# Mixer's first products: one pair of features per landed chunk, the second pair behind the loop; the turns of the constants and of the latent rows placed earlier

## The chip, the cores and the metric

The kernel runs on one core of a Trainium2 chip. The metric is the device time of one execution in microseconds (us), lower is better. The engines named below are TensorE (PE, with its weight loads as PEld), VectorE (DVE), ScalarE (ACT), GpSimd (POOL) and SyncE (SP, which here only issues DMAs). All data is f32.

## The reference, cut to what matters

Two transformer-like blocks follow each other on x of 256 tokens by 1024. The change touches the very beginning of the first block:

```python
h = rms_norm(x, g_mix)
proj = h @ w_in                      # 256 x 1024 by 1024 x 2208
c_q, c_kv, k_rope = proj[:, :256], proj[:, 256:384], proj[:, 384:416]   # "latent rows", 416 wide
feat = proj[:, 416:]                 # 14 x 128 features for the RWKV heads
q = rms_norm(c_q, g_cq) @ w_uq       # and k, v from rms_norm(c_kv, g_ckv): attention of the mixer
...
feat = feat + (prev - feat) * mu     # then r, k, v, w, a, g of the RWKV group
```

Attention and the RWKV recurrence follow, then the output product, a mixture of 32 small experts, and the whole second block.

## The kernel before, in words

The kernel is written in raw engine programs: each engine has its own list, and semaphores tie them. The order on each engine is the order of the code; nothing is rescheduled. Named steps (STEPS, lines 96 to 176) give each engine's semaphore values: `pe_f.raise_by(ins, "c 0")` raises the step by TensorE, `act.wait_ge(*pe_f("c 0"))` waits for it. The value of a name is its position in the list, so the list has to follow the program's order.

The mixer's start, in the order of work:

- SP loads x, g_mix, the eight chunks of w_in (`w_in_sb[:, k, :]`, 1104 KB each, one semaphore `ld_win[k]` each, L610), then w_uq, w_uk, w_uv.
- ACT, after its squares of x, issues 14 small loads of constant rows (`rows`, semaphore `ld_rows`, L949), and then ten "front" loads (L968 to L977: positions, g_qn, g_kn, w2, a2, g2, the two ln rows, and g_ffn into `gcol` last). They share one semaphore, `ld_front`.
- DVE normalises x (`xn`), TensorE turns it (L1326), DVE copies it out as `xT`.
- **The loop over the chunks** (L1330 to L1345): for chunk k, TensorE waits for `ld_win[k]`, does the latent rows of both token halves (`c`, two matmuls 128x416 into PSUM banks 0 and 1, L1337) and then the features of pairs 0 and 1 (`feat 0`, `feat 1`: four matmuls 128x256 into banks 4 to 7, L1343). A pair is 2 x 128 features. The sums over k end with the eighth chunk. An f32 matmul is two MATMUL records in the trace.
- Behind the loop TensorE waits for `ld_rows` and turns the constant rows to columns (`cols`, L1347), does the third pair (`features(2)`, 16 matmuls, L1352), then waits for the step `c normed` and turns the normalised latent rows (`c turned`, six transposes, L1385), then half of the fourth pair (`feature(3, 0)`), and with cT the products `qkv 0` (L1364 to L1367).
- **DVE's list** in this stretch: copy `cols` (L2363); wait for `ld_front`; cast the positions (L2366); 17 small operations for the rotary angles (L2368 to L2379); wait for ACT's `c squares`; two operations (`c var`, L2382 and L2383); wait for ACT's square root `c std` (L996); reciprocal and four scalings of c_sb (L2385 to L2388), which raise `c normed`; wait for `c turned`; three copies to cT (L2395); then the token mixing of pairs 0 to 2 (`mixed r` and one more, L2402 and L2403), and `rope(0)` from L2415, which waits for ACT's squares of `qkv 0`.
- **ACT's list**: copies of c (L981), squares of c (L984 to L988), c std (L996), sine (L997), copies of the pairs out of PSUM (`raw 0`, `raw 1`, `raw 2`, L1004), then the squares of `qkv 0` (L1009, L1010).
- **POOL** scales the router weights by a column of `cols` (L904) after its own loads; its next step waits for `qk 1`.
- SP's next load (w_o, L617) waits for `feat 5`, some 50 us later in the program; the loads of the experts' weights behind it wait for further steps of the mixer ("pv", "bonus", "y 3", "y gated 1"), and later ones for the use of the place that they overwrite.

Of the kernel before, what the change touches and what calls it, by code (L numbers as in the profile page):

```python
# [15 lines left out]
P = 128  # L16
D = 1024
S = 256
TT = S // P
KD = D // P  # L20
# [7 lines left out]
C_W = Q_RANK + KV_RANK + ROPE  # L28
# [39 lines left out]
NROWS = _at  # L68
# [9 lines left out]
class Steps:  # L78
# [12 lines left out]
    def __call__(self, name):  # L91
# [6 lines left out]
        "ident", "all",  # L98
    ],
    "pe_front": [  # L100
# [77 lines left out]
def build(nc, x, positions, g_mix, w_in, g_cq, w_uq, g_ckv, w_uk, w_uv, g_qn, g_kn, g_mla_out, rw_mu, rw_w0, rw_w2,  # L178
# [4 lines left out]
    with ExitStack() as ctx:  # L183
# [13 lines left out]
        xT = sb("xT", [P, KD, S])  # L197
        work = sb("work", [P, 14368])
        c_sb = sb("c_sb", [P, TT, C_W])
        ident = sb("ident", [P, P])  # L200
# [6 lines left out]
        rows = sb("rows", [P, P])  # L207
        cols = sb("cols", [P, NROWS])
# [6 lines left out]
        ps = ctx.enter_context(nc.psum_tensor("ps", [P, 8, 512], F32))  # L215
# [30 lines left out]
        w_in_sb = cut(ring, 0, KD, IN_W)  # L246
# [8 lines left out]
        feat = cut(work, 3600, NF, S)  # L255
# [56 lines left out]
        ld_x, ld_rows, ld_front, ld_gain = sem("ld_x"), sem("ld_rows"), sem("ld_front"), sem("ld_gain")  # L312
# [5 lines left out]
        pe_f, act_f, dve_f = steps("pe_front"), steps("act_front"), steps("dve_front")  # L318
# [107 lines left out]
        EARLY = 2  # L426
# [890 lines left out]
        def _(pe):  # L1317
            mm, turn_ = pe.matmul, pe.transpose
# [3 lines left out]
            for g in range(2):  # L1322
                for t in range(TT):
                    pe.wait_ge(*dve_f(f"xn {t}"))
                    for k in range(4):
                        ins = turn_(ps[:, 2 * t + g, k * P:(k + 1) * P],  # L1326
                                    by_chunk(xn[:, t, :])[:, 4 * g + k, :], ident[:, :])
                    pe_f.raise_by(ins, f"xT {t} {g}")

            for k in range(KD):  # L1330
                pe.wait_ge(ld_win[k], 16)
                if k % 4 == 0:
                    pe.wait_ge(*dve_f(f"xT 1 {k // 4}"))
                if k == 0:
                    pe.wait_ge(*dve_f("xT 0 1"))
                for t in range(TT):
                    ins = mm(ps[:, t, 0:C_W], xT[:, k, t * P:(t + 1) * P], w_in_sb[:, k, 0:C_W], start=(k == 0), stop=(k == KD - 1))  # L1337
                    if k == KD - 1:
                        pe_f.raise_by(ins, f"c {t}")
                for i in range(EARLY):  # L1340
                    for u in range(2):
                        f0 = C_W + (2 * i + u) * P
                        ins = mm(ps[:, 4 + 2 * i + u, 0:S], w_in_sb[:, k, f0:f0 + P], xT[:, k, :], start=(k == 0), stop=(k == KD - 1))  # L1343
                    if k == KD - 1:
                        pe_f.raise_by(ins, f"feat {i}")  # L1345
            pe.wait_ge(ld_rows, 16 * 14)
            pe_f.raise_by(turn_(ps[:, 3, 0:NROWS], rows[0:NROWS, :], ident[0:NROWS, 0:NROWS]), "cols")  # L1347

            def feature(i, u):
                f0 = C_W + (2 * i + u) * P  # L1350
# [6 lines left out]
            def features(i):  # L1357
                for u in range(2):
                    feature(i, u)
# [16 lines left out]
                        ins = turn_(ps[0:QK, 4 + g, a * P:(a + 1) * P], qk[:, t, 4 * g + a, :], ident[:, :])  # L1376
                    pe_f.raise_by(ins, f"qkT {4 * t + g}")

            features(2)
            pe.wait_ge(*dve_f("c normed"))  # L1380
            pe.wait_ge(*act_f("c 1"))
            for t in range(TT):
                for j in range(3):
                    at = (j % 2) * S + t * P
                    ins = turn_(ps[:, j // 2, at:at + P], c_sb[:, t, j * P:(j + 1) * P], ident[:, :])  # L1385
            pe_f.raise_by(ins, "c turned")
            pe.wait_ge(*act_f("raw 0"))
            feature(3, 0)
            pe.wait_ge(ld_uq, 48)
# [18 lines left out]
            for j in range(J):  # L1408
                ins = mm(ps[0:2 * J, 3, 0:S], head_sums[:, j, :], tmp_f[:, j, :], start=(j == 0), stop=(j == J - 1))
# [4 lines left out]
            for j in range(J):  # L1414
                ins = mm(ps[:, 2 + j // 2, (j % 2) * S:(j % 2 + 1) * S], head_spread[0:2 * J, j, :], kk_n[0:2 * J, :], start=True, stop=True)
# [26 lines left out]
            for h in range(H):  # L1442
                for b in range(2):
                    i = 2 * h + b
# [1769 lines left out]
```

## Time and profile before

| What | Value |
|---|---|
| time, median of 3 runs | 1850.13 us (1850.08 to 1850.28) |
| the profiled execution's own time | 1853.81 us |
| its span in the trace | 1852.1 us |
| PE busy / PEld / DVE / ACT / POOL | 1729.8 / 918.3 / 444.1 / 198.7 / 42.2 us |
| mean granted clock of TensorE | 0.973 of full speed |
| chain of waits, share of the span | PE 79%, DMA 12%, DVE 5% |
| DMA | 548.22 MB, 296 GB/s on average |

The page is read as follows. Busy is the sum of an engine's instructions. The chain of waits is followed back from the last instruction: at each step to what released it. "Idle before" is the time in which the engine stood before an instruction. The granted clock is the share of 2.4 GHz that TensorE was given: 1.00 is 2.4 GHz, 0.50 is 1.2 GHz. The profiled execution took 1.7 us more than its span and 3.7 us more than the median of the runs.

### The profile page before, as it was taken

What the parts mean: (1) busy time and instruction counts of PE and PEld (TensorE: products, weight loads), DVE (VectorE), ACT (ScalarE), POOL (GpSimd) and SP (SyncE); (2) the same over time, 40 slices, a digit from 0 to 9 for tenths busy, and PEclk for the clock granted to TensorE, in tenths of its full rate; (3) what the DMA queues carried; (4) which work ended last, traced back from release to release, by engine and by line L of the source; (5) the groups of instructions that cost most, each with busy time, mean ns of one, the idle gap of its engine ahead of it and who ended that gap; (6) DMA issues with size and microseconds to landing.
All of it is one profiled execution on the core that took longest, in us unless ns stands there. A gap on an engine that the chain in (4) does not pass through costs nothing.

```text
span 1852.1 us, 21628 instructions
## 1 busy us (share of the span) xinstructions
PE 1729.8 (93%) x9470; PEld 918.3 (50%) x9470; DVE 444.1 (24%) x768; ACT 198.7 (11%) x334; POOL 42.2 (2%) x126
## 2 busy tenths in 40 slices
PE   7988987676999999999999999999999999999988
PEld 5778664343764444548563334354333334444443
DVE  2766532111732000037340010110101001100003
ACT  1342021111121000010210000000000000000011
POOL 5002000000000000000000000000000000000000
PEclk9978999888999999999989999999999999999999
DMA  7031469999764332352388999999999999999991
GB/s 277 4 151 57 174 254 421 422 422 409 285 238 182 136 136 68 139 213 66 141 314 324 410 416 410 417 397 410 417 409 418 409 417 397 411 412 414 408 393 41
DMA packets 136507, 548.22 MB, mean 296 GB/s; under 512 B 7585, under 2 KB 12818, under 8 KB 109282
## 3 DMA queue, kind: packets, MB, share of 16 engines
q1 hardware_dynamic: 133280, 540.67, 73.9%
q0 software_dynamic: 1664, 5.05, 0.7%
q10 hardware_dynamic: 1474, 1.19, 0.3%
q8 instruction: 71, 1.16, 0.3%
q14 instruction: 18, 0.15, 0.0%
HBM read 543.51 MB, written 1.05 MB: 294 GB/s over the span
## 4 chain that ended last, share of the span: by engine, by line
PE 79%; DMA 12%; DVE 5%; ACT 1%; SPq 1%; issue 1%; DVEq 0%; ACTq 0%
PE ps L2096 14%; PE ps L2103 10%; PE ps L2137 7%; DMA ring<-in_w_down 7%; DMA ring<-in_exp_w 5%; PE ps L2145 5%; PE ps L1804 5%; PE ps L1979 4%; PE ps L1953 4%; PE ps L1994 4%; PE ps L1851 3%; PE ps L1743 2%; PE ps L1515 2%; PE ps L1923 1%; PE ps L1891 1%; PE ps L1634 1%
## 5 line engine op out<-in xcount | busy, mean ns | idle before, releaser
L2096 PE MATMUL ps<-ring,xT 128*128 128x512 f32 x592 | 258.4, 594 | 3.2 <-DMA ring<-in_exp_w 2.5
L2103 PE MATMUL ps<-ring,xT 128*64 128x512 f32 (+3 forms) x1312 | 193.4, 480 | 3.1 <-DMA ring<-in_exp_w 3.1
L2096 PEld LDWEIGHTS ps<-ring,xT 128*128 128x128 f32 x592 | 111.3, 190 | 144.5 <-issue 139.3
L2137 PE MATMUL ps<-ring,work 128*128 128x512 f32 x320 | 144.9, 611 | 8.1 <-DMA ring<-in_exp_w 4.7
L3044 DVE TENSOR_TENSOR work<-work,ps 128x512 f32<-128x512 f32 (+3 forms) x32 | 38.3, 1197 | 474.4 <-PE ps L2096 339.8
L2103 PEld LDWEIGHTS ps<-ring,xT 128*64 128x64 f32 (+1 forms) x1312 | 73.5, 127 | 115.1 <-issue 97.4
L2137 PEld LDWEIGHTS ps<-ring,work 128*128 128x128 f32 x320 | 61.6, 195 | 87.6 <-issue 84.4
L1258 ACT ACTIVATE work<-ps 128x512 f32<-128x512 f32 (+3 forms) x32 | 21.1, 660 | 719.4 <-PE ps L2096 402.7
L2145 PE MATMUL ps<-ring,work 128*64 128x512 f32 (+1 forms) x576 | 96.2, 523 | 1.9 <-DVE work L3054 1.9
L1804 PE MATMUL ps<-xT,ring 128*128 128x256 f32 x384 | 83.5, 380 | 0.0
L1953 PE MATMUL ps<-ring,work 128*128 128x512 f32 x176 | 77.6, 593 | 0.6 <-DVE work L2909 0.6
L1979 PE MATMUL ps<-ring,xT 128*128 128x512 f32 (+1 forms) x192 | 77.6, 557 | 0.3 <-ACT xT L1157 0.3
L1804 PEld LDWEIGHTS ps<-xT,ring 128*128 128x128 f32 x384 | 72.8, 190 | 9.9
L1721 PE MATMUL ps<-ring,work 128*32 128x256 f32 x944 | 59.5, 405 | 19.4 <-DMA ring<-in_w_up 18.3
L1994 PE MATMUL ps<-ring,xT 128*128 128x512 f32 (+1 forms) x192 | 77.6, 557 | 0.0
L3054 DVE COPY work<-ps 128x512 f32<-128x512 f32 (+3 forms) x32 | 24.6, 770 | 208.8 <-PE ps L2116 159.0
L1743 PE MATMUL ps<-ring,work 128*32 128x512 f32 x256 | 39.6, 772 | 23.5 <-DMA ring<-in_w_down 21.9
L2145 PEld LDWEIGHTS ps<-ring,work 128*64 128x64 f32 (+1 forms) x576 | 32.5, 128 | 58.0 <-issue 51.0
L2851 DVE SCALAR_TENSOR_TENSOR work<-work,c_sb 128x256 f32<-128x256 f32 x120 | 58.2, 485 | 4.3
L1979 PEld LDWEIGHTS ps<-ring,xT 128*128 128x128 f32 x192 | 36.4, 190 | 40.0 <-issue 38.7
L1851 PE MATMUL ps<-ring,work 128*128 128x512 f32 x128 | 55.9, 592 | 0.0
L1721 PEld LDWEIGHTS ps<-ring,work 128*32 128x32 f32 x944 | 31.8, 117 | 44.8 <-DMA ring<-in_w_up 16.7
(537 smaller groups left out, 1690.7 us busy)
## 6 DMA issues: line engine op xcount, KB each, us to landing
ring<-in_exp_w SPq DMA_DIRECT2D x147, 2048.0 KB, 23.6
work<-in_exp_w SPq DMA_DIRECT2D x21, 2048.0 KB, 23.6
ring<-in_w_down SPq DMA_DIRECT2D x32, 1024.0 KB, 18.2
ring<-in_w_up SPq DMA_DIRECT2D x31, 1024.0 KB, 20.2
ring<-in_dense_w SPq DMA_DIRECT2D x15, 2048.0 KB, 8.0
ring<-in_w_gate SPq DMA_DIRECT2D x28, 1024.0 KB, 17.1
ring<-in_w_in SPq DMA_DIRECT2D x6, 2048.0 KB, 14.3
ring<-in_w_in SPq DMA_DIRECT2D x8, 1104.0 KB, 15.3
```

The lines of the kernel that those rows point to most:

```text
L1721: ins = mm(ps[32 * j:32 * j + 32, 2, n * F1:(n + 1) * F1], xg[:, k, 32 * j:32 * j + 32], half_place(4 * n + j, it)[:, k * F1:(k + 1) * F1] ...
L1743: ins = mm(ps[32 * j:32 * j + 32, 4 + n, :], hT[:, c, 32 * j:32 * j + 32], w, start=(c == 0), stop=(c == 1), tile_position=(0, 32 * j))
L1804: ins = mm(ps[:, bank, half * S:(half + 1) * S], w[:, k, i * P:(i + 1) * P], xT[:, k, :], start=(k == 0), stop=(k == KD - 1))
L1851: ins = mm(ps[:, 4 + 2 * t + n, :], mT[:, 4 * a + k, t * P:(t + 1) * P], wo[a][:, k, n * 512:(n + 1) * 512], start=(a == 0 and k == 0), st ...
L1953: ins = mm(ps[:, 4 + 2 * t + n, :], hT[:, c, :], w[:, c, n * 512:(n + 1) * 512], start=(u == 0 and c == 0), stop=(u == len(UD) - 1 and c = ...
L1979: ins = mm(ps[:, t, 0:UD[u]], xT[:, k, t * P:(t + 1) * P], chunked(place(n1), UD[u])[:, k, :], start=(k == 0), stop=(k == KD - 1))
L1994: ins = mm(ps[:, 2, 0:UD[u]], xT[:, k, t * P:(t + 1) * P], chunked(place(n3), UD[u])[:, k, :], start=(k == 0), stop=(k == KD - 1))
L2096: ins = mm(ps[:, bank + b, :], slots_k(m, k), w[:, i, b * 512:(b + 1) * 512], start=start, stop=stop)
L2103: ins = mm(ps[n * j:n * (j + 1), bank, 0:c], slots_k(m, k), columns, start=start, stop=stop, tile_position=(0, n * j))
L2137: ins = mm(ps[:, 4 + b, :], turned[:, 4 * a + c, :], w[:, c, b * 512:(b + 1) * 512], start=(first and c == 0), stop=(final and c == 3))
L2145: ins = mm(ps[n * j:n * (j + 1), 5 + m, 0:y], turned[:, at % per, n * (at // per):n * (at // per + 1)], w[:, c, col:col + y], start=(first ...
L2851: ins = stt(yv[:, j, :], vp[:, j, tap:tap + S], cw[:, tap, j:j + 1], yv[:, j, :], ALU.mult, ALU.add)
```

## The change

TensorE's list alone changes; the names in STEPS move with it.

1. In the loop over the chunks only the first pair is computed beside the latent rows (two matmuls 128x256 in place of four).
2. The second pair (`feat 1`, 16 matmuls) runs behind the loop, over all eight chunks.
3. The turn of the constant rows (`cols`), with its wait for `ld_rows`, stands behind chunk 5 instead of behind the loop.
4. The turn of the latent rows (`c turned`), with its waits for `c normed` and `c 1`, stands ahead of `features(2)` instead of behind it.

```diff
     "pe_front": [
-        "xT 0 0", "xT 1 0", "xT 0 1", "xT 1 1", "c 0", "c 1", "feat 0", "feat 1", "cols", "feat 2", "c turned", "qkv 0",
+        "xT 0 0", "xT 1 0", "xT 0 1", "xT 1 1", "cols", "c 0", "c 1", "feat 0", "feat 1", "c turned", "feat 2", "qkv 0",
...
+            def early_feature(i, k):
+
+                for u in range(2):
+                    f0 = C_W + (2 * i + u) * P
+                    ins = mm(ps[:, 4 + 2 * i + u, 0:S], w_in_sb[:, k, f0:f0 + P], xT[:, k, :], start=(k == 0), stop=(k == KD - 1))
+                if k == KD - 1:
+                    pe_f.raise_by(ins, f"feat {i}")
+
             for k in range(KD):
                 pe.wait_ge(ld_win[k], 16)
...
-                for i in range(EARLY):
-                    for u in range(2):
-                        f0 = C_W + (2 * i + u) * P
-                        ins = mm(ps[:, 4 + 2 * i + u, 0:S], w_in_sb[:, k, f0:f0 + P], xT[:, k, :], start=(k == 0), stop=(k == KD - 1))
-                    if k == KD - 1:
-                        pe_f.raise_by(ins, f"feat {i}")
-            pe.wait_ge(ld_rows, 16 * 14)
-            pe_f.raise_by(turn_(ps[:, 3, 0:NROWS], rows[0:NROWS, :], ident[0:NROWS, 0:NROWS]), "cols")
+                early_feature(0, k)
+                if k == 5:
+                    pe.wait_ge(ld_rows, 16 * 14)
+                    pe_f.raise_by(turn_(ps[:, 3, 0:NROWS], rows[0:NROWS, :], ident[0:NROWS, 0:NROWS]), "cols")
+            for k in range(KD):
+                early_feature(1, k)
...
-            features(2)
             pe.wait_ge(*dve_f("c normed"))
             pe.wait_ge(*act_f("c 1"))
...
             pe_f.raise_by(ins, "c turned")
+            features(2)
             pe.wait_ge(*act_f("raw 0"))
```

TensorE's list before, from the eighth chunk to the turn of the latent rows; `ring` is where w_in lies, `dve_front` and `act_front` are the semaphores of DVE's and ACT's named steps:

```order
L1337 MATMUL ps<-ring,xT 128x416 [waits ld_win_7]
L1337 MATMUL ps<-ring,xT 128x416
L1343 MATMUL ps<-xT,ring 128x256 x4
L1347 MATMUL ps<-ident,rows 128x81 [waits ld_rows]
L1352 MATMUL ps<-xT,ring 128x256 x16
L1385 MATMUL ps<-ident,c_sb 128x128 [waits act_front,dve_front]
L1385 MATMUL ps<-ident,c_sb 128x128 x5
```

And now, from the end of chunk 5 to the fourth pair (lines behind the loop have moved by 5 or 6):

```order
L1334 MATMUL ps<-xT,ring 128x256 x2
L1351 MATMUL ps<-ident,rows 128x81 [waits ld_rows]
L1345 MATMUL ps<-ring,xT 128x416 [waits ld_win_6]
L1345 MATMUL ps<-ring,xT 128x416
L1334 MATMUL ps<-xT,ring 128x256 x2
L1345 MATMUL ps<-ring,xT 128x416 [waits ld_win_7]
L1345 MATMUL ps<-ring,xT 128x416
L1334 MATMUL ps<-xT,ring 128x256 x18
L1390 MATMUL ps<-ident,c_sb 128x128 [waits act_front,dve_front]
L1390 MATMUL ps<-ident,c_sb 128x128 x5
L1358 MATMUL ps<-xT,ring 128x256 x16
```

What stands between the last latent product and the latent turn is 18 matmuls 128x256 now, where it was four, one transpose and 16; the 16 of `features(2)` stand behind the turn.

DVE's list has the same operations in the same order. Before, at the place where it takes the columns:

```order
L2363 COPY cols<-ps 128x81 [waits pe_front,dve_front]
L2366 CAST small<-pos_i 128x2 [waits ld_front,dve_front]
L2368 TENSOR_TENSOR small<-small 128x32 [waits consts,dve_step]
L2371 TENSOR_SCALAR small<-small 128x32 [waits dve_step]
L2372 TENSOR_SCALAR small<-small 128x32 [waits dve_step]
```

Now:

```order
L2369 COPY cols<-ps 128x81 [waits pe_front,dve_front]
L2372 CAST small<-pos_i 128x2 [waits ld_front,dve_front]
L2374 TENSOR_TENSOR small<-small 128x32 [waits consts,dve_step]
L2377 TENSOR_SCALAR small<-small 128x32 [waits dve_step]
L2378 TENSOR_SCALAR small<-small 128x32 [waits dve_step]
```

Nothing moved here but the line numbers: the wait for the front loads still stands between the columns and the angles.

## Rows read from the trace of the kernel before

**Rows 1.** Chain of waits, 37:53 us; columns: start us, us, what.

```profile
37.67 1.40 PE ps L1337 x4
39.07 1.73 PE ps L1343 x8
40.80 0.09 PE ps L1347
...
41.25 0.18 DVE small L2366
...
47.93 0.87 PE ps L1385 x6
48.80 3.46 PE ps L1352 x16
52.26 2.58 PE ps L1364 x8
```

**Rows 2.** The same chain, 67:79 us.

```profile
67.76 10.37 PE ps L1352 x48
...
78.16 0.61 ACT work L1004
```

**Rows 3.** Timeline of PE, start of the loop; start us, us, engine, line, operation.

```profile
14.92 2.29 PE L1337 MATMUL ps<-ring,xT 128*128 128x416 f32 x4
```

**Rows 4.** DMA issues: queue, operation, count, KB each, us from issue to landing.

```profile
ring<-in_w_in SPq DMA_DIRECT2D x1, 1104.0 KB, 23.0
...
pos_i<-in_positions ACTq DMA_DIRECT2D x2, 0.5 KB, 10.5
...
rtr<-in_router_w POOLq DMA_DIRECT2D x1, 32.0 KB, 8.4
...
gcol<-in_g_ffn ACTq DMA_DIRECT2D x1, 4.0 KB, 20.8
```

**Rows 5.** Timelines of SP, ACT and POOL: the issues of those loads.

```profile
2.18 4.78 SPq L610 DMA_DIRECT2D ring<-in_w_in  x8
...
13.51 0.85 ACTq L977 DMA_DIRECT2D pos_i<-in_positions  x2
...
18.25 0.92 ACTq L977 DMA_DIRECT2D gcol<-in_g_ffn  x1
...
30.16 0.90 POOL L901 DMA_DIRECT2D rtr<-in_router_w  x1
41.37 0.73 POOL L904 TENSOR_TENSOR rtr<-rtr,cols 128x320 f32<-128x320 f32 x1 [10.31 <-DVE cols L2363]
```

**Rows 6.** Timelines of DVE and ACT, 38:59 us; in brackets idle before, and releaser.

```profile
41.45 0.69 DVE L2368 TENSOR_TENSOR small<-small 128x32 f32<-128x32 f32 x1
42.18 0.18 DVE L2371 TENSOR_SCALAR small<-small 128x32 f32<-128x32 f32 x1
...
58.14 0.95 DVE L2415 TENSOR_REDUCE small<-work 128x8 f32<-128x768 f32 x1 [1.83 <-ACT work L1010]
...
41.53 0.19 ACT L988 ACTIVATION_READ_ACCUMULATOR work<-c_sb 128x1 f32 x1
```

**Rows 7.** Timeline of PE: L1743 undisturbed, and behind two long stops.

```profile
263.17 3.64 PE L1743 MATMUL ps<-ring,work 128*32 128x512 f32 x32 [0.52 <-DVE work L2771]
...
310.60 6.61 PE L1743 MATMUL ps<-ring,work 128*32 128x512 f32 x32 [4.90 <-DMA ring<-in_w_down]
...
429.96 4.96 PE L1743 MATMUL ps<-ring,work 128*32 128x512 f32 x32 [4.91 <-DMA ring<-in_w_down]
```

**Rows 8.** Timeline of PE: a group behind a short stop.

```profile
87.06 2.97 PE L1415 MATMUL ps<-st,ring 8*128 8x256 f32 x8 [2.23 <-DVE st L2457]
```

**Rows 9.** Stretches: length, busy us of PE, PEld, DVE, ACT, POOL, granted clock, DMA share, GB/s.

```profile
90.00:100.00 10.00, 10.00 (x27) 7.43 (x27) 4.29 (x6) 1.90 (x4) 0.00 (x0) 0.59 0.01 2
...
310.00:317.00 7.00, 6.40 (x32) 1.59 (x32) 0.00 (x0) 0.00 (x0) 0.00 (x0) 0.53 1.03 424
...
350.00:400.00 50.00, 33.14 (x343) 17.34 (x341) 10.11 (x14) 6.40 (x8) 0.00 (x0) 0.92 1.01 422
```

## The prediction

> **What bounds the kernel now.** I read the chain of waits first, because the change touches only the first 60 us and its worth is what the chain says there. The chain runs on TensorE through the loop over the chunks: 1.40 us for the latent rows and 1.73 us for two pairs of features per chunk, 3.13 together, with the turn of the constant rows at 40.80 [rows 1]. From 41.25 on the chain names DVE's angles and ACT's root, then the turn of the latent rows at 47.93 [rows 1]. That looks like 7 us which an earlier turn of the constants could shorten. It is not so: TensorE was not idle meanwhile. It did the third pair (`features(2)`), which by the same 0.865 us for a pair and a chunk (1.73 / 2) is 8 x 0.865 = 6.92 us, from 40.89 to 47.81, so it stood 0.12 us before the turn. The two routes are nearly even, and TensorE's own work is the bound. Behind the turn it works on without a gap: half a pair 3.46, `qkv 0` from 52.26 [rows 1], and so on to 78.13, where ACT follows [rows 2]. DVE in the same stretch stands 1.83 us for the squares of `qkv 0` [rows 6], so DVE follows `qkv 0`, not the reverse.
>
> **The DMA behind DVE's list.** The view that decides is the one of DMA issues. DVE's cast of the positions waits for all ten front loads. The last, g_ffn into gcol, is issued at 18.25 [rows 5] and lands 20.8 us later [rows 4]: at 39.05. The stretch of 36 to 40 us still moves 66 GB/s and agrees [rows 9]. Before, this wait was invisible, since the columns came at 40.97 anyway and the cast went at 41.25 [rows 1].
>
> **Part 1 and 2, the pairs.** No matmul is added or removed. A chunk costs 1.40 + 0.865 = 2.265 us in the loop, and the second pair 8 x 0.865 = 6.92 us behind it. The loop starts at 14.92, its first latent group being 0.89 longer (2.29 against 1.40) [rows 1, 3]. So chunk 7 starts at 14.92 + 0.89 + 7 x 2.265 + 0.09 (the constants' turn) = 31.75, the loop ends at 34.02, and `feat 1` at 40.94. Before, the same work ended at 40.89: nothing is gained, nothing lost. The chunks are needed earlier, chunk 7 at 31.75 and not at 37.67. It lands 23.0 us after an issue that lies before 6.96 (2.18 + 4.78), hence by 29.9 at the latest [rows 4, 5]; that leaves about 2 us, and I take no wait.
>
> **Part 3, the constants.** The turn comes at 14.92 + 0.89 + 6 x 2.265 = 29.40. The trace has no landing of the rows' loads. The nearest rows are the positions, issued behind them on the same queue from 13.51 and landed 10.5 us later by the median of two, about 24.2 [rows 4, 5]. I take that as the latest time of the rows and no wait; the far end is that they land with the last front load, 39.05, a wait of 9.65 us. The Trainium skill, "DMA: Bandwidth & Descriptors", section "Two DMAs through the same engine are not ordered", says that nothing orders the completions of separate DMAs, so the positions' landing is no proof for the rows; no row here can settle it. Behind the columns nothing on the path gains: DVE gets them at 29.6 instead of 41, but its next instruction stands at the wait for the front loads until 39.05. Queued behind that cast are the angles, `c var`, the reciprocal and the scalings that raise `c normed`, and so the whole latent turn.
>
> **The angles.** From the cast at 41.25 to the latent turn at 47.93 there are 6.68 us [rows 1]. One of them will shrink: L2368 took 0.69 where its neighbour of the same 128x32 took 0.18, and it ended at 42.14, with POOL's L904 (41.37 + 0.73 = 42.10) [rows 5, 6]. POOL now waits for its router loads: issue 30.16 plus 8.4 [rows 4, 5] is 38.56, so L904 runs from 38.6 to 39.3 and is over before L2368. That gives back 0.2 to 0.5 us, since it may hold the cast instead; I take 0.4. The "GPSIMD Engine Reference" of the Trainium skill, section "1. Specifications", says that POOL and DVE share their SBUF interfaces and get in each other's way where a DVE instruction has two SBUF inputs, as L2368 has; by it the whole 0.5 comes back, by a DVE operation that is simply slow none does. The chain so gives the latent turn at 39.1 + 6.68 - 0.4 = 45.4. ACT's squares are no obstacle: before they ended at 41.72, 4.05 us after chunk 7 began at 37.67 [rows 1, 6], so now at 35.8.
>
> **Part 4, the latent turn moved up.** Here the change costs. TensorE is done with `feat 1` at 40.94 and finds the turn next, whose input is ready at 45.4: it stands **4.4 us**, where before `features(2)` covered all but 0.12. Queued behind the waiting instruction are `features(2)`, the half pair and `qkv 0`, all of which could have run. `qkv 0` starts at 45.4 + 0.87 + 6.92 + 3.46 = 56.65 against 52.26: **+4.4 us**. cT is early and helps nobody, as `qkv 0` stands behind 10.4 us of features. DVE's mixing of pairs 0 and 1 gets ahead, but `rope(0)` waits for the squares of `qkv 0` [rows 6], so its idle time grows from 1.83 to some 6 us.
>
> **The clock.** A stop of this length has a second price. Behind stops of 4.90 and 4.91 us the 32 records of L1743 took 6.61 and 4.96 us instead of 3.64 [rows 7], and the stretch of 310 to 317 shows a granted clock of 0.53, nearly all of it at 1.2 GHz [rows 9]. Even a stop of 2.23 us ahead of 87.06 was followed by a low clock [rows 8]: 0.59 on average over 90 to 100, 8.2 us at 1.2 GHz [rows 9]. So I take a fall here too. Price: 1.32 to 2.97 us by rows 7; the work behind the stop is matmuls without a gap, as there, so **2.3 us**, a little over the middle of 2.15, because six transposes come first. The low end is 0 (no fall); the high end is 4.1, half of the 8.2 in rows 9.
>
> **Sum.** 4.4 + 2.3 = +6.7 us, all on TensorE's own path, and nothing later gives it back. SP's next loads wait for steps of the mixer (`feat 5` and on), so they start later by the same amount, and the experts' stage is filled by its loads (DMA share 1.01, 422 GB/s over 350 to 400 [rows 9]): a stream that starts later ends later. Against the profiled execution's own 1853.81 that is 1860.5; that execution took 3.7 us more than the median of the runs, and what is added is the same to both: 1850.13 + 6.7 = **1856.8**.
>
> **Rivals.** (a) *No fall of the clock.* The stop stands, the clock holds: +4.4, 1854.5. Against it stand both long stops of rows 7 and the short one of rows 8. (b) *The delay moves a later low stretch away.* The clock fell at about 88 behind a short stop [rows 8], and whether it falls for so little may depend on where the stop comes to lie in time. If the 8.2 us low of rows 9 do not come, 4.1 of the 6.7 go back, or a little more with what lay before 90: 1852.3, inside the bound. (c) *The front loads do not hold the cast*, the other side: if they are complete before 40.94 - 6.3 = 34.6 instead of 39.05, DVE does the angles before `feat 1` ends, TensorE finds `c normed` ready, and the 0.12 of before goes: 1850.0. For it: a landing is read from one execution. Against it: data still moved at 36 to 40 us, the queue's load is not changed, and 4.4 us is a large error for a landing. (d) *The rows' loads come last.* The loop stops behind chunk 5 for up to 9.65 us; the latent chain then ends before `feat 1` does, so the second stop goes: about +9.7, with the clock +12, 1862. Even then nothing is shortened, because TensorE has the same work ahead of `qkv 0`. A gain of over 3.7 us has no mechanism here except (b) with a second low stretch missing as well.
>
> **Chances.** 0.2% is 3.7 us, about what a measurement can tell from no change. Forecast with stop and clock 0.66, its own range 1855.3 to 1858.6; (a) 0.08; (d) 0.03: these three are slower by over 3.7, **0.77**. (b) 0.09 and (c) 0.10 are within it, **0.19**. Faster **0.04**. The range of **1852.0 to 1859.5** leaves out (c), (d) and the gain, 0.17, and takes in (b) and the upper bound of the clock's price (4.4 + 4.1 = +8.5, 1858.6).
>
> **What would show it.** In the trace of the changed kernel: `feat 1` ends near 40.9; the cast starts at 39.1 and not at 30; L2374 (the former L2368) takes under 0.4 us; before the latent turn (L1390) PE stands over 4 us for DVE's c_sb; the first of the 32 records behind it take some 0.43 us each and the rest 0.22, so that they last about 9 us instead of 7.11; the squares of `qkv 0` come 6 to 7 us later, and the span grows by as much. The forecast is wrong if DVE's cast starts before 35, if PE waits at L1351 or at chunks 6 and 7, or if the low stretch at 88 to 98 does not come back at its new place.

## The result, and the profile after

| | before | changed |
|---|---|---|
| median of 20 runs | 1849.87 us | 1858.32 us |
| lowest to highest | 1844.89 to 1853.74 | 1850.07 to 1862.44 |
| ratio | | 1.0044, interval 1.0036 to 1.0053 |
| profiled execution | 1853.81 | 1857.92 |
| span of the trace | 1852.1 | 1856.2 |
| PE busy | 1729.8 | 1730.5 |

The change makes the kernel 8.45 us slower by the medians, between 6.7 and 9.8 us by the interval. TensorE does the same work. In the profiled pair it is busy only 0.7 us longer, so what that pair shows is nearly all standing time; slower stretches early in it are offset by faster ones late. It shows only 4.1 us in all, for a reason given below.

The chain of waits of the changed kernel, 18:62 us; columns: start us, us, what.

```profile
18.19 20.98 DMA gcol<-in_g_ffn
...
44.71 0.36 DVE c_sb L2393
45.44 1.54 PE ps L1390 x6
46.98 11.05 PE ps L1358 x48
58.03 2.58 PE ps L1370 x8
```

In [rows 1] the chain ran through the loop on TensorE. Now one transfer of 4 KB replaces the whole loop in it: issued at 18.19, it holds the chain for 20.98 us. Then come DVE's 6 us of angles and scalings, and only then TensorE: six transposes (L1390), the features (L1358) and `qkv 0` (L1370), at 58.03 against 52.26.

DMA issues of the changed kernel, the row of that transfer; the last number is us from issue to landing.

```profile
gcol<-in_g_ffn ACTq DMA_DIRECT2D x1, 4.0 KB, 21.0
```

It answers to the 20.8 in [rows 4]: the landing did not move. What moved is the work that needs it. Timelines of the changed kernel, DVE, POOL and PE; in brackets the idle time before, and who ended it.

```profile
28.99 0.24 DVE L2369 COPY cols<-ps 128x81 f32<-128x81 f32 x1 [13.40 <-PE ps L1351]
39.26 0.17 DVE L2372 CAST small<-pos_i 128x2 f32<-128x2 int32 x1 [10.02 <-DMA gcol<-in_g_ffn]
39.46 0.19 DVE L2374 TENSOR_TENSOR small<-small 128x32 f32<-128x32 f32 x1
...
38.61 0.73 POOL L904 TENSOR_TENSOR rtr<-rtr,cols 128x320 f32<-128x320 f32 x1 [7.37 <-DMA rtr<-in_router_w]
```

```profile
32.42 7.93 PE L1334 MATMUL ps<-xT,ring 128*128 128x256 f32 x36
45.44 1.54 PE L1390 MATMUL ps<-ident,c_sb 128*128 128x128 f32 x6 [5.09 <-DVE c_sb L2394]
46.78 11.25 PE L1358 MATMUL ps<-xT,ring 128*128 128x256 f32 x48
```

DVE has the columns at 28.99, twelve microseconds earlier than before, and then stands 10.02 us at the next instruction, for the same landing. TensorE ends `feat 1` at 40.35 and stands 5.09 us at L1390. The six transposes then take 1.54 us, 0.26 each, where [rows 1] has 0.87 for six; the first features behind them are slow as well.

Stretches of the changed kernel: length, busy us of PE, PEld, DVE, ACT and POOL, granted clock, DMA share, GB/s.

```profile
40.00:50.00 10.00, 4.91 (x20) 4.09 (x19) 7.03 (x27) 2.72 (x5) 0.00 (x0) 0.83 0.00 1
50.00:60.00 10.00, 10.00 (x45) 8.24 (x44) 4.18 (x10) 0.60 (x1) 0.00 (x0) 1.00 0.00 1
...
90.00:100.00 10.00, 7.77 (x22) 5.35 (x20) 5.73 (x9) 3.56 (x7) 0.26 (x1) 0.63 0.07 15
100.00:110.00 10.00, 10.00 (x35) 7.70 (x35) 5.69 (x6) 2.88 (x7) 0.00 (x0) 0.69 0.00 0
```

Behind the stop the clock is low for a short time (0.83 over 40 to 50) and full again by 50. From the start of the transposes to `qkv 0` it is 57.87 - 45.44 = 12.4 us, by the timeline; where this work ran undisturbed (e2, below) it is 11.0. So the fall costs 1.4 us there. The second low stretch is that of [rows 8, 9], at its new place. It is longer than before: over 90 to 110 the clock is 0.63 and 0.69, so 7.4 + 6.2 = 13.6 us at 1.2 GHz, against 8.2 + 2.0 = 10.2 us over 80 to 100 before (the 2.0 from a clock of 0.90 over 80 to 90; over 100 to 110 it was 1.00). The same group shows it, timeline of PE of the changed kernel:

```profile
92.85 3.78 PE L1421 MATMUL ps<-st,ring 8*128 8x256 f32 x8 [2.23 <-DVE st L2463]
```

The stop of 2.23 us is that of [rows 8], but all eight records are slow (3.78 for 2.97). The extra 3.4 us at half speed are worth 1.7 us: the delay grows from 5.8 us at this group (92.85 - 87.06) to 7.3 at the features behind it (111.00 - 103.66). Of the two further profiles of the changed kernel (e8 and e11 below), e11 has the same two stretches at 0.62 and 0.70, again 13.6 us, and e8 at 0.72 and 0.76, 10.4 us, as before.

That this stretch grew because of the stop at the latent turn is not shown, and two runs below speak against it. e3, whose stop is filled and whose clock is 1.00 over 40 to 60, has the long form too; e4, with the longest stop of all, has the short one (0.88 and 0.61 over 90 to 110: 2.4 + 7.8 = 10.2 us). The stretches of e3:

```profile
90.00:100.00 10.00, 8.32 (x18) 5.81 (x19) 4.67 (x6) 3.40 (x8) 0.00 (x0) 0.58 0.05 13
100.00:110.00 10.00, 9.84 (x40) 7.64 (x39) 6.75 (x6) 3.12 (x8) 0.00 (x0) 0.73 0.00 0
```

That is 8.4 + 5.4 = 13.8 us. Why the length differs stays open.

Later the delay is not constant. By the starts of the same instructions in DVE's list it is 7.0 to 7.5 us for most of the way to 240, mostly 8.5 to 10 between 240 and 470 (on TensorE 438.48 against 429.96 for the second long stop of [rows 7]), and 7.0 to 7.1 from 478 to 928. e8 shows another course for the same kernel: 6.7 at 112, about 6 to 470, 4.5 from 478 to 928, and 6.5 at the end.

**Why the profiled pair ends only 4.1 apart.** The cause lies some 800 us behind the edit. Over 935 to 945 the execution of before ran at a granted clock of 0.64, and that of after at 0.83; the delay falls from 7.0 to about 4.4 there. The execution of before is 3.9 us above its own median, that of after 0.4 below. I take this as chance between executions: the same kernel spreads over 9 to 12 us in these two series (up to 14 in a later one of before, 1842.22 to 1856.09), and the three profiles of the changed kernel differ among themselves in which stretches run at the low clock. What makes them differ was not tested. Totals therefore rest on many runs, and the profiles on single places.

### The profile page after: what moved, and what is told of

It reads as the page before. It is cut to its first block, busy times and chain, and to the rows that moved or that the text cites. A ratio compares the mean times of both kernels' runs of the same rounds, so it can differ in the third digit from the quotient of the medians.

```text
span 1856.2 us, 21628 instructions
## 1 busy us (share of the span) xinstructions
PE 1730.5 (93%) x9470; PEld 918.2 (49%) x9470; DVE 443.7 (24%) x768; ACT 198.7 (11%) x334; POOL 42.4 (2%) x126
## 3 DMA queue, kind: packets, MB, share of 16 engines
q8 instruction: 71, 1.16, 0.3%
HBM read 543.51 MB, written 1.05 MB: 293 GB/s over the span
## 4 chain that ended last, share of the span: by engine, by line
PE 77%; DMA 14%; DVE 5%; ACT 2%; issue 1%; SPq 1%; ACTq 0%; DVEq 0%
PE ps L2102 15%; PE ps L2109 10%; DMA ring<-in_w_down 7%; PE ps L2143 7%; DMA ring<-in_exp_w 6%; PE ps L2151 5%; PE ps L1810 4%; PE ps L1985 4%; PE ps L1959 4%; PE ps L2000 4%; PE ps L1857 3%; PE ps L1749 2%; PE ps L1521 2%; PE ps L1929 1%; PE ps L1897 1%; PE ps L1640 1%
## 5 line engine op out<-in xcount | busy, mean ns | idle before, releaser
L2143 PEld LDWEIGHTS ps<-ring,work 128*128 128x128 f32 x320 | 61.4, 195 | 87.1 <-issue 83.8
L1959 PEld LDWEIGHTS ps<-ring,work 128*128 128x128 f32 x176 | 33.4, 190 | 41.6 <-issue 40.7
```

What stands on the lines that cost most here:

```text
L1959: ins = mm(ps[:, 4 + 2 * t + n, :], hT[:, c, :], w[:, c, n * 512:(n + 1) * 512], start=(u == 0 and c == 0), stop=(u == len(UD) - 1 and c = ...
L2143: ins = mm(ps[:, 4 + b, :], turned[:, 4 * a + c, :], w[:, c, b * 512:(b + 1) * 512], start=(first and c == 0), stop=(final and c == 3))
```

## The experiments

Runs of before that stand beside these had medians of 1850.98 (e1 to e4), 1849.52 (e5 to e8, 24 runs with one outlier of 6852.83) and 1850.39 us (e9 to e11). The theory: TensorE stands for `c normed`, because DVE's angles wait for the last of ten front loads, and a fall of the clock comes on top. Rivals: another part of the change costs the time (the wait for the rows, the chunks that are needed earlier, the pairs behind the loop), or the place in time of a later low stretch does.

### e1: only part 4 undone

```diff
+            features(2)
             pe.wait_ge(*dve_f("c normed"))
...
             pe_f.raise_by(ins, "c turned")
-            features(2)
```

> The changed kernel with one part undone: the turn of the latent rows stands behind the third pair again; the loop, the second pair behind it and the earlier turn of the constants stay. Theory S (the cost is TensorE's stop at the latent turn for DVE's chain behind the last front load): the third pair covers 40.9 to 47.8, c normed comes at 45.4 all the same, no stop over 0.2 us, qkv 0 starts at 52.2 +/- 0.7, time within 2 us of the kernel before. Rival L (the split of the pairs over the loop, or the wait for the constants inside it, costs time by itself): the stop at the turn goes, yet the time stays 3 us or more above before, and PE shows waits inside the loop.

Measured: 1850.47 us (12 runs, 1848.47 to 1852.75), ratio to before 0.9999, interval 0.999 to 1.0008. Timeline of PE and DVE, e1:

```profile
40.32 7.07 PE L1358 MATMUL ps<-xT,ring 128*128 128x256 f32 x32
47.22 0.82 PE L1391 MATMUL ps<-ident,c_sb 128*128 128x128 f32 x6
...
39.41 0.17 DVE L2372 CAST small<-pos_i 128x2 f32<-128x2 int32 x1 [10.04 <-DMA gcol<-in_g_ffn]
```

DVE waits for the load exactly as in the changed kernel, 10.04 us, and it costs nothing: `features(2)` lies over it, and the turn has no stop. Parts 1 to 3 alone are worth nothing either way. The same run shows that in the kernel before the angles were not on the path, although [rows 1] names them: DVE's last scaling of c_sb ends at 45.54 here and at 47.88 before, and the time is the same.

### e4: only part 4 done, in the kernel before

```diff
-            features(2)
             pe.wait_ge(*dve_f("c normed"))
...
             pe_f.raise_by(ins, "c turned")
+            features(2)
```

> The kernel before with one part of the change alone: the latent turn stands ahead of the third pair; both pairs stay in the loop and the constants' turn stays behind it. Theory S: TensorE reaches the turn at 40.9, c normed comes at 47.9 as before (columns at 41.0, cast at 41.25), the stop is 7.0 us, the clock falls; qkv 0 starts at 52.3 + 7 + 1.3 to 3 = 60.5 to 62.3, time +8 to +11 over before, more than the changed kernel. Rival L: the latent turn's place costs little and the time lies under that of the changed kernel.

Measured: 1861.82 us (6 runs, 1859.25 to 1863.06), ratio 1.0063, interval 1.005 to 1.0077. Timeline of PE, e4:

```profile
47.72 1.54 PE L1384 MATMUL ps<-ident,c_sb 128*128 128x128 f32 x6 [7.07 <-DVE c_sb L2388]
49.05 12.61 PE L1352 MATMUL ps<-xT,ring 128*128 128x256 f32 x48
```

Without the earlier columns DVE starts where it did before, and the whole 7 us of the third pair come to light as a stop. The transposes take 1.54 and the features 12.61 us (10.53 at full clock, e2 below), so the fall costs 0.67 + 2.08 = 2.7 us behind this stop and `qkv 0` is 9.4 us late. The earlier columns of part 3 therefore do shorten the stop that part 4 makes, by 2 us; they do not remove it.

### e2: the changed kernel, the positions on a semaphore of their own

```diff
-            for dst, src in front:
-                act.dma_start(dst, src).then_inc(ld_front, 16)
+            for n, (dst, src) in enumerate(front):
+                act.dma_start(dst, src).then_inc(ld_pos if n < 2 else ld_front, 16)
...
-            dve.wait_ge(ld_front, 16 * 10)
+            dve.wait_ge(ld_pos, 32)
...
+            dve.wait_ge(ld_front, 16 * 8)
             rope(0)
```

> The changed kernel, but the two loads of the positions raise a semaphore of their own, and DVE's cast waits for these two alone; it waits for the other eight front loads only ahead of rope(0). Theory S: the cast starts when the columns are copied, at 29.3, the angles end at 33.5, c normed follows ACT's squares of the last chunk at about 38.0 to 38.5, before feat 1 ends at 40.9; no stop at the latent turn and no fall of the clock there; qkv 0 starts at 52.1 +/- 0.7, time within 2 us of before, 8 us under the changed kernel. Rival L: the time stays 3 us or more above before. Rival G (the gain that moving the turns up could look for exists once the loads are out of the way): 2 us or more below before; theory S gives none, since the work of TensorE ahead of qkv 0 is the same.

Measured: 1851.09 us (12 runs, 1847.49 to 1854.84), ratio 1.0003, interval 0.9991 to 1.0015. Timelines of DVE and PE, e2:

```profile
30.11 0.24 DVE L2369 COPY cols<-ps 128x81 f32<-128x81 f32 x1 [14.38 <-PE ps L1351]
30.39 0.17 DVE L2372 CAST small<-pos_i 128x2 f32<-128x2 int32 x1
...
36.45 0.17 DVE L2388 TENSOR_SCALAR small<-small 128x2 f32<-128x2 f32 x1 [2.18 <-ACT work L988]
...
41.31 0.82 PE L1390 MATMUL ps<-ident,c_sb 128*128 128x128 f32 x6
41.97 10.53 PE L1358 MATMUL ps<-xT,ring 128*128 128x256 f32 x48
```

The two loads that the angles need were there at 30.39. With them alone in the wait the cast follows the copy at once, `c normed` is ready at 38.85, and the early turn finds its input: no stop, 0.82 us for the transposes, 10.53 for the features. The whole cost is gone with the change otherwise kept. With e1 this shows the cause: an early consumer and a late input, each harmless alone. The turn is now 6.6 us earlier than in the kernel before, and nothing is won by it, as `qkv 0` (52.33) stands behind the same TensorE work.

### e6: the kernel before, with the same semaphore for the positions

> The kernel before, but DVE's cast waits for the two loads of the positions alone, on a semaphore of their own. Theory S: nothing changes, as the columns come at 41.0 there and the last front load at 39.1 is hidden behind them: c normed at 47.9, qkv 0 at 52.3 +/- 0.7, time within 2 us of before. Rival G (the angles are on the path that sets the end, as the chain of waits names them): a gain of 1 us or more.

The diff is that of e2. Measured: median 1850.92 us (12 runs, one of them an outlier of 5002.74), ratio 1.0007, interval 0.9995 to 1.0019; the turn stands at 48.57 and `qkv 0` at 52.74. So the wait for the front loads cost the kernel before nothing. The run says no more than that: its cast still waits for the columns and goes at 41.89, so the angles are no earlier in it. That they were not on the path is shown by e1.

### e3, e7, e9: the stop filled with work that nobody needs

```diff
+            for _ in range(11):
+                mm(ps[:, 2, 0:S], w_in_sb[:, 0, C_W:C_W + P], xT[:, 0, :], start=True, stop=True)
             pe.wait_ge(*dve_f("c normed"))
```

These are to take the clock's price from the stop and leave the delay. The edit shown is that of e3; e7 has 10 such matmuls; e9 has 5 of 128x512 in their place. The results of the added products are not used.

> The changed kernel with 11 extra matmuls 128x256 into a free PSUM bank ahead of the latent turn, whose result nobody reads: 11 x 0.432 = 4.75 us of work in the stop of 5.1 us of the changed kernel's trace. The stop's own length stays, only TensorE is not idle in it. Theory S with the clock as second term: c normed still at 45.4, granted clock 1.00 from 40 to 60, the transposes take 0.87 instead of 1.54 and the 48 records behind them 10.4 instead of 11.1, so qkv 0 starts at 56.7 instead of 58.0, and the time falls 1 to 2.5 us below the changed kernel, to +5.5 to +7 over before. Rival: the clock has no part and all is the stop: qkv 0 and the time stay as in the changed kernel (+8). Rival: all is clock: the time falls to within 2 us of before.

> The changed kernel with 10 extra matmuls instead of 11 in the stop ahead of the latent turn, 4.32 us of work, so that they end before c normed is there. Beside the changed kernel on the same chip. Theory S: the turn starts at 45.3 to 45.5 and lasts 0.87, qkv 0 starts at 56.5; time 1.3 to 3 us under the changed kernel if that earlier start reaches the end. Rival (what the clock does later in the program, which is not the same from run to run, hides a difference of this size): the trace shows qkv 0 1.3 us earlier and the times of the two do not differ by more than their spread.

> The changed kernel with the stop filled again, by 5 matmuls 128x512 (5 x 0.86 = 4.3 us) instead of 10 or 11 matmuls 128x256. The two kernels filled before had qkv 0 1.3 to 2.4 us earlier than the changed kernel and yet no shorter time; in both, and in no other trace of this case, PE stood 2.1 and 2.6 us with nothing to wait for at the first matmul of the second block near 480. Theory H (that later stop comes from where the added instructions put this place in TensorE's stream): with half as many added the stop may go, and then the time is 1.3 to 3 us under the changed kernel on the same chip. Rival Z (the earlier start is lost to the clock later in the program by chance): no such stop, and no shorter time either.

| | us, runs | ratio to before | features L1358 | `qkv 0` |
|---|---|---|---|---|
| changed, first profile | 1858.32, 20 | 1.0044 (1.0036 to 1.0053) | 11.25 | 57.87 |
| e8, changed again, beside e7 | 1856.92, 6 | 1.0034 (1.0018 to 1.0051) | 12.17 | 58.79 |
| e11, changed again, beside e9 | 1859.35, 9 | 1.0049 (1.0029 to 1.0069) | 11.36 | 57.51 |
| e3 | 1860.67, 6 | 1.0059 (1.0045 to 1.0074) | 10.53 | 56.69 |
| e7 | 1859.82, 6 | 1.0053 (1.0037 to 1.0069) | 10.53 | 56.35 |
| e9 | 1853.09, 12 | 1.0010 (0.9992 to 1.0027) | 10.53 | 56.41 |

> The changed kernel itself, a second profile, beside the filled one on the same chip. Theory S: DVE's cast at 39.1 to 39.4 behind the last front load, latent turn at 45.3 to 45.6, a stop of 4.4 to 5.1 us, qkv 0 at 58.0 to 59.6 according to how long the low clock lasts behind the stop; time +6.5 to +9 over before.

> The changed kernel, a third profile, on the same chip as the widely filled one. Theory S: latent turn at 45.3 to 45.6 behind DVE's chain from the last front load, qkv 0 at 58.0 to 59.6, time +6 to +9 over before.

Timelines of PE: e9 at the fill, the turn and the features, then e8 at the same two places.

```profile
40.16 4.46 PE L1386 MATMUL ps<-xT,ring 128*128 128x512 f32 x10
45.34 0.87 PE L1392 MATMUL ps<-ident,c_sb 128*128 128x128 f32 x6 [0.72 <-DVE c_sb L2396]
46.05 10.53 PE L1358 MATMUL ps<-xT,ring 128*128 128x256 f32 x48
```

```profile
45.45 1.54 PE L1390 MATMUL ps<-ident,c_sb 128*128 128x128 f32 x6 [4.49 <-DVE c_sb L2394]
46.79 12.17 PE L1358 MATMUL ps<-xT,ring 128*128 128x256 f32 x48
```

With TensorE at work until 0.7 us before the turn, transposes and features run at full clock at the same place in the program. That settles the rival that a stop leaves the clock alone: from the transposes to `qkv 0` it is 56.41 - 45.34 = 11.1 us in e9, and 12.4, 13.3 (58.79 - 45.45) and 12.5 in the three profiles of the changed kernel (e11's transposes start at 44.98), so the fall costs 1.4 to 2.3 us. Without a stop (e2) it is 11.0.

The totals did not follow in e3 and e7, which were to come out below the changed kernel and did not; their intervals overlap with that of the changed kernel's first result and, for e7, with that of e8 beside it. Their traces have a stop that no other trace has, inside the first products of the second block; timelines of PE, e3 and e7:

```profile
479.60 0.45 PE L1812 MATMUL ps<-xT,ring 128*128 128x256 f32 x1
482.62 3.72 PE L1812 MATMUL ps<-xT,ring 128*128 128x256 f32 x16 [2.56 <-issue]
```

```profile
474.40 0.89 PE L1812 MATMUL ps<-xT,ring 128*128 128x256 f32 x3
477.41 8.86 PE L1812 MATMUL ps<-xT,ring 128*128 128x256 f32 x32 [2.13 <-issue]
```

TensorE stands 2.56 and 2.13 us between records of one group, and the profile shows nothing that it waits for ("issue"). A stop of this kind stands in every trace a few microseconds earlier, ahead of the first turn of the second block (L1661, L1667): 2.75 in before and e8, 1.05 in the first profile of the changed kernel, 1.0 to 2.9 in all; e3 and e7 have 1.09 and 1.00 there and the second stop on top. The two kernels have 11 and 10 matmuls more in TensorE's list. e9, with half as many more, has no second stop, and its total is below that of e11 on the same chip by 6.3 us of the medians, with the two intervals barely apart (up to 1.0027, from 1.0029). That the length of the list makes this stop is a guess that e9 agrees with, and nothing more. The 6.3 us are more than the 1.3 to 3 expected and than the 1.5 that e11's own fall cost at `qkv 0`. In the traces another part shows: the low stretch behind the kk spread is 10.2 us in e9 (0.65 and 0.84 over 90 to 110) and 13.6 in e11, so the features behind it are 2.7 us apart (107.99 and 110.69). e9's profiled execution was its slowest (1858.66), so its trace cannot say where the rest lies.

### e5 and e10: a version that uses the early turn

If cT is early, `qkv 0` can go ahead of the fourth pair, and DVE, which stood 1.83 us for it [rows 6], can start its rotations earlier. Behind them hangs the stop of [rows 8]. e5 is e2 with `qkv 0` ahead of `features(3)`, `qkv 1` ahead of `features(6)`, and `kk sums` ahead of `features(4)`. e10 is e5 with one ACT instruction moved:

```diff
+            act.wait_ge(*dve_f("kk var"))
+            act_f.raise_by(act.activation(kk_n[0:2 * J, :], kk_n[0:2 * J, :], ACT.Sqrt), "kk std")
             raw_in(4)
...
                 turned_qk(g)
-            act.wait_ge(*dve_f("kk var"))
-            act_f.raise_by(act.activation(kk_n[0:2 * J, :], kk_n[0:2 * J, :], ACT.Sqrt), "kk std")
```

> e2_positions with TensorE's order changed behind the latent turn: qkv 0 ahead of both halves of the fourth pair, qkv 1 ahead of pair 6, and the kk sums ahead of pair 4. Nothing is added or left out. In the trace of before the rope chain on DVE hangs on qkv 0 (DVE starts 1.6 us behind its end and works to the square-root step of kk at 87.0 with one wait), so what counts is when qkv 0 ends, and that the kk sums are there when the second rope ends. Theory: qkv 0 starts when the third pair is copied out, at 49.3 instead of 52.3; rope(1) ends near 80 instead of 82.8, and L1421 (spread of kk) starts near 84.3 instead of 87.1: 2.7 us less, and up to 5 more where the low clock behind the stop ahead of 87 stays away; time 2 to 6 us under before. Rival: TensorE's own work ends at 80 either way and the turns of q and k behind it are the bound: less than 1 us at L1421, time as before.

e5 measured: 1850.0 us (11 runs, 1839.89 to 1852.78), ratio 0.9991, interval 0.9974 to 1.0008. Timelines of PE, ACT and DVE, e5:

```profile
86.17 1.99 PE L1417 MATMUL ps<-st,ring 8*128 8x256 f32 x8 [1.16 <-DVE st L2460]
...
83.88 0.40 ACT L1035 ACTIVATE st<-st 8x256 f32<-8x256 f32 x1
...
84.38 1.74 DVE L2460 RECIPROCAL st<-st 8x256 f32<-8x256 f32 x1 [1.63 <-ACT st L1035]
```

The stop shrinks from 2.23 to 1.16 us and does not go, and a low stretch still follows (0.92 and 0.74 over 80 to 100, 6.8 us). DVE has its rotations done, but the root of the kk sums (L1035) stands behind ACT's copies of pair 4 and of the turned q and k and starts at 83.88, and the reciprocal and then the spread wait for it. Three of the eleven runs took 1840 to 1841 us, at a mean granted clock of 0.978 or 0.979; the others 1848 and more, at 0.972 to 0.975. The profiled execution was one of the three, so its span of 1838.1 is not the kernel's usual one.

> e5_early_qkv with ACT's square root for kk ahead of its copies of pair 4 and of the turned q and k. In the trace of e5 the root stood behind these copies, from 80.8 when its input was there to 83.9, and DVE waited 1.6 us for it; TensorE's turns of q and k ended near 85.0. Theory: the reciprocal starts at 82.8 instead of 84.4, and kk spread starts when the turns end, at 85.1 instead of 86.2: 1.1 us earlier than in e5 and 2 us earlier than before; the time lies 1 to 5 us under before if the low clock behind it does not get longer. Rival: the low stretches of the clock, which come and go from run to run, outweigh it: no difference that can be told from before.

e10 measured: **1840.21 us** (12 runs, 1837.28 to 1847.51), ratio to before **0.9955**, interval 0.9938 to 0.9973: 5.0 to 11.5 us faster than the kernel before. Timelines of ACT, DVE and PE, and the stretches, e10; last, one stretch of the kernel before:

```profile
79.98 0.42 ACT L1025 ACTIVATE st<-st 8x256 f32<-8x256 f32 x1 [7.56 <-DVE st L2456]
...
81.94 1.74 DVE L2460 RECIPROCAL st<-st 8x256 f32<-8x256 f32 x1
...
84.12 1.99 PE L1417 MATMUL ps<-st,ring 8*128 8x256 f32 x8
86.04 1.99 PE L1423 MATMUL ps<-work,ring 64*128 64x256 f32 x8
87.96 3.72 PE L1432 MATMUL ps<-work 96*128 96x256 f32 x16
```

```profile
80.00:90.00 10.00, 9.73 (x59) 7.99 (x57) 6.59 (x10) 8.79 (x17) 1.15 (x1) 1.00 0.07 15
90.00:100.00 10.00, 9.84 (x52) 8.18 (x51) 9.56 (x9) 4.30 (x7) 0.00 (x0) 1.00 0.00 0
```

```profile
80.00:90.00 10.00, 7.04 (x36) 4.32 (x34) 8.41 (x17) 5.50 (x11) 1.35 (x1) 0.90 0.06 13
```

The root runs at 79.98, the reciprocal is over at 83.68, and the spread starts at 84.12 without a stop. The clock stays at 1.00 over 80 to 100, where before it was 0.90 and 0.59 [rows 9]. So the eight records of the spread take 1.99 us and not 2.97 [rows 8]. The features behind them (L1358) start at 95.75, against 103.66 before: 7.9 us. Up to here the gain is a stop of 2.2 us and the low stretch behind it. The new order also takes away a shorter stop ahead of them (0.73 us at 82.88 before), so the stop of 2.2 us is not all that differs.

The medians, 1850.39 and 1840.21, are 10.2 apart. Part of what lies above 7.9 shows in the traces at the next low stretch; timelines of PE, before and e10, the same two groups:

```profile
118.99 7.09 PE L1455 MATMUL ps<-xn,work 128*128 128x64 f32 x32 [1.24 <-ACT work L1072]
125.87 3.62 PE L1459 MATMUL ps<-xn,work 128*128 128x64 f32 x16
```

```profile
112.35 4.06 PE L1457 MATMUL ps<-xn,work 128*128 128x64 f32 x32
116.25 1.95 PE L1461 MATMUL ps<-xn,work 128*128 128x64 f32 x16
```

They start 6.6 us earlier in e10 and end 11.3 us earlier, because in before they run at 1.2 GHz (clock 0.50 over 120 to 130) and in e10 mostly do not. Whether the usual run of e10 has this too is open, as e10 was profiled in its fastest run (1837.28). Five of its twelve runs took 1843.98 us and more, at a mean clock of 0.974 to 0.977 against 0.978 to 0.980 in the others: a low stretch that is there in some executions remains somewhere.

## The prediction, point by point

- **The front loads hold the cast: right.** Forecast for the cast 39.1, measured 39.26 (e1: 39.41).
- **Parts 1 to 3 cost and gain nothing: right**, by e1 and e2. The columns were copied at 28.99, forecast 29.6; the rows' loads had landed, and L1351 had no wait. The first latent group took 1.64 us and not 2.29 this time, so `feat 1` ended at 40.35 and not at 40.94, and the stop grew by that.
- **The angles: right.** L2374 took 0.19 us, so 0.50 came back where 0.4 was taken; POOL's L904 ran at 38.61 as forecast. By the rule of the Trainium skill's "GPSIMD Engine Reference", section "1. Specifications", which the prediction names, the whole 0.5 was due. The trace agrees: apart from POOL the operation takes the 0.19 of its neighbours. But the prediction's other possibility came too, in e8: there POOL's L904 ran from 38.69 to 39.41 and the cast, started at 38.96, took 0.48 instead of 0.17 us and ended at 39.44. The turn came at 45.44, forecast 45.4.
- **The stop: right in kind and place, its size within 1.2 us**: 5.09, 4.49 (e8) and 3.26 us (e11) in the three profiles, forecast 4.4. What is steady is its end, the turn at 45.44, 45.45 and 44.98; its start follows the loop, which began at 15.02, 15.29 and 15.51 with a first latent group of 1.64, 1.97 and 2.50 us.
- **The clock: right that it falls, its size at the upper end of what came.** Forecast 2.3 us (0 to 4.1); measured up to `qkv 0` 1.4, 2.3 (e8) and 1.5 (e11). The transposes were slow in all three, 1.54 us, which is 0.67 of it; what varies is the features behind them, 11.25 to 12.17 for 10.53. The price taken from [rows 7] had 32 records of another matmul with a stream of loads beside it, and it came out too large in two of three.
- **`qkv 0` late by 6.7**: 5.8 in the first profile, 6.7 in e8 (58.79 against 52.10 by the timelines), 5.4 in e11. In the first profile the clock's term was what was too large; in e11 the turn was also 0.4 us earlier.
- **The low stretch at 88 to 98 comes back: right, and it came longer.** That is the term that the sum did not have. The sum moved this stretch and took its length as fixed; in two of three profiles it grew by 3.4 us at half speed, 1.7 us, and in the one with the later `qkv 0` (e8) it did not. No run shows that the change itself made it grow, as e3 has it without the stop. Forecast +6.7, delay behind this place +7.3 (e8 6.7, e11 7.0), median +8.45. What lies between 7.3 and 8.45 is not placed; it is within what medians of 20 can say, and the medians of e8 and e11 lie 7.4 and 9.0 above those of before beside them. So in the first profile the number is close partly by luck: a clock term that was 0.9 us too large stands in for a longer low stretch that was not foreseen.
- **Nothing later gives it back: right by the medians.** The first trace still has 7.1 us at 928, and its smaller difference at the end is the clock over 935 to 945, above. Single executions do gain and lose some microseconds on the way (e8: 6.7, then 4.5, then 6.5).
- **Rivals.** (a), no fall of the clock, is refuted by the transposes of 1.54 us in three profiles of the changed kernel and by e9. (b), a later low stretch moved away, did not happen by the shift alone; but its mechanism is real, since e10 does away with the same stretch with the stop ahead of it gone. (c), loads that do not hold the cast, and (d), rows that come last, are refuted by the timeline of DVE.
- **Two readings of the prediction are loose, and change no term by more than 0.2 us.** The 66 GB/s over 36 to 40 us are in the trace, but not in [rows 9], to which they are put down. And the 0.89 us of the first latent group takes a timeline's 2.29 against the chain's 1.40; within the timeline the first chunk is 0.73 longer than the next (18.77 - 14.92 against 3.12).
- **That nothing could be shortened** holds for this change. e10 shows that the early turn has a use once `qkv 0` and ACT's root follow it forward.

## What to carry to other kernels

Before a wait is moved up, list all that its producer still waits for, down to the DMAs: one semaphore over ten loads makes the first consumer wait for the last of them, and a chain that names an engine does not show that load while something else covers it. Work that is placed ahead of a wait is its cover; moving the wait up takes the cover away from everything queued behind it. A step that comes early pays only if its consumers move forward too, on every engine in the chain. In this kernel a stop of 2.2 us of TensorE was worth closing for the clock behind it more than for its own length (7.9 us at the features that follow).

## What the runs showed of the hardware

- A load of 4 KB took 20.8 and 21.0 us from issue to landing in the first pair of profiles (19.9 to 21.3 over all thirteen) while megabytes of other loads were in flight; two loads of 0.5 KB a few places ahead of it on the same queue took 10.5 and 10.6 (median of the two).
- DVE operations beside one of POOL ended within 0.04 us of it: `small` of 128x32 at 42.14 in 0.69 us for 0.19 (before), the cast at 39.44 in 0.48 for 0.17 (e8). In e2 and e5 it was a scaling beside POOL's DMA issue of the router weights: 0.36 and 0.64 for 0.18, ending at 31.18 and 31.13 with the issue.
- One stop of 2.23 us ahead of matmuls with 8, 64 and 96 rows went with 10.2 to 13.8 us at 1.2 GHz in the eleven profiles that have it, a loss of 5 to 7 us at half speed, and its shorter form of 1.16 us (e5) with 6.8; stops of 3.3 to 7.1 us ahead of 128-row work cost 1.4 to 2.7 us. Without the stop the same small matmuls ran at 2.4 GHz (e10). No run separates the size of the matmuls from their place in the program.
- Ten or eleven matmuls more in TensorE's list went with a second stop of 2.1 to 2.6 us at 430 us' distance, with no releaser in the profile, close behind one of 1.0 to 2.9 us that every trace has. The cause is open.
- The same kernel spreads over 9 to 14 us between executions in the longer series, with the mean granted clock going with it (e5: 0.978 at 1840, 0.974 or 0.975 at 1850). The first pair of profiles shows 4.1 us where the medians of 20 runs show 8.45.
